# Convolution stage: taps accumulated in PSUM, moving averages on GpSimd, second memory's key slabs in two halves

### What is the reference?

```
h = rmsnorm(x);  u, a, b = split(h @ w_in)            # 512 + 512 + 512 columns
pooled = moving mean of u over 2, 4, 8, 16 tokens - u  # one window for each 128 channels
ya = (pooled @ pool_w) * pool_scale
cv = causal depthwise convolution of a * sigmoid(b), 31 taps, + bias
yb = silu(layernorm(cv));  x = x + concat(ya, yb) @ w_out
k_l, v_l = split(rmsnorm(mem) * g_l @ w_kv_l)          # layers l = 0, 1; 256 memory rows
```

### What does the change do?

- `whole` holds for `kv0` alone; `kv1` 0 to 3 are split and multiplied in two halves (`memory_keys`, three products a block, N = 256). `EARLY` is `kv1` 0 and 1, placed ahead of `kv0` 4.
- Taps write to a PSUM bank (5 or 6) and read it back; only a tile's last tap writes `cv` in SBUF.
- GpSimd makes the four windows, the pooled low halves and the low halves of `m1`; `m1_hi` takes the place of `u_pad`, so it is made after the fourth window.
- Two memory tiles share a bank, and one copy moves both.
- VectorE's and ScalarE's orders are rewritten to match; the layer norm's steps come one slab earlier.

```diff
@@ -63,7 +63,7 @@
-    return ORDER[n][0] == "kv0" or ORDER[n][0] == "kv1" and ORDER[n][1] < 4
+    return ORDER[n][0] == "kv0"
@@ -76,9 +76,9 @@
-EARLY = [AT["kv1", 4], AT["kv1", 5]]
+EARLY = [AT["kv1", 0], AT["kv1", 1]]
 LOADS = [_n for _n in range(NSLAB) if _n not in EARLY]
-LOADS[LOADS.index(WHOLE_SLABS[ROUND - 6]):LOADS.index(WHOLE_SLABS[ROUND - 6])] = EARLY
+LOADS[LOADS.index(WHOLE_SLABS[ROUND - 4]):LOADS.index(WHOLE_SLABS[ROUND - 4])] = EARLY
@@ -244,6 +244,7 @@
         cv = put("cv", [P, 4, T])
+        u_pad_at = here[0]
@@ -346,7 +347,7 @@
         m1 = at("m1", [P, DT, MEM], h_at + size([P, DT // 2, T]))
-        m1_hi = at("m1_hi", [P, DT, MEM], xa_at, f32r)
+        m1_hi = at("m1_hi", [P, DT, MEM], u_pad_at, f32r)
@@ -890,6 +891,37 @@
+            def pooled_low(g):
+                pool.wait_ge(poolhi_done, g + 1)
+                nc.gpsimd.tensor_tensor(pooled_lo[:, g, :], pooled[:, :], pooled_hi[:, g, :].bitcast(f32), SUB)\
+                    .then_inc(poollo_done, 1)
+            pool.wait_ge(pads_ready, 2)
+            pool.wait_ge(consts_done, 1)
+            for g, w in enumerate(WINDOWS):
+                pool.wait_ge(tile_free, TILE0["pc_in"] + 8 + g + 1)
+                src, n, bufs = u_pad[:, g, :], 1, [pool_a, pool_b]
+                wait(pool, pooled_ready, g)
+                while n < w:
+                    dst = bufs[0]
+                    link(nc.gpsimd.tensor_tensor(dst[:, 2 * n - 1:], src[:, 2 * n - 1:], src[:, n - 1:16 + T - n], ADD))
+                    src, n = dst, 2 * n
+                    bufs.reverse()
+                first = src[:, 16:16 + w]
+                link(nc.gpsimd.tensor_scalar(first, first, float(w), None, MUL))
+                link(nc.gpsimd.tensor_tensor(first, first, inv16[:, 0:w], MUL))
+                mean = bufs[0][:, 16:]
+                link(nc.gpsimd.tensor_scalar(mean, src[:, 16:], 1.0 / w, None, MUL))
+                if g:
+                    pooled_low(g - 1)
+                    pool.wait_ge(poollo_done, g)
+                nc.gpsimd.tensor_tensor(pooled[:, :], mean, u_pad[:, g, 16:], SUB).then_inc(pooled_ready, 1)
+            pooled_low(3)
+            for i in range(DT):
+                pool.wait_ge(m1_done, DT + i + 1)
+                nc.gpsimd.tensor_tensor(m1_lo[:, i, :], m1[:, i, :], m1_hi[:, i, :].bitcast(f32), SUB).then_inc(mem_lo, 1)
@@ -1087,7 +1119,12 @@
                     pe.wait_ge(mix_step, 4)
-                    turn_tiles(mem_nat, 4 + DT, 2, range(4 + 4 * s, 8 + 4 * s))
+                    pe.wait_ge(pre_done, 4 + 4 * s)
+                    for i in range(4):
+                        for t in range(2):
+                            m = nc.tensor.transpose(bank[(4, 7)[i // 2]][:, i % 2 * MEM + t * P:i % 2 * MEM + (t + 1) * P],
+                                                    mem_nat[:, t, (4 * s - 8 + i) * P:(4 * s - 7 + i) * P], ident[:, :])
+                        m.then_inc(pre_ready, 1)
@@ -1102,10 +1139,10 @@
-                n, m = AT[f"kv{layer}", s], (m0, m1)[layer]
+                n, m = AT[f"kv{layer}", s], m0
...
                 if s == 0:
-                    pe.wait_ge(m1_done if layer else m0_done, DT)
+                    pe.wait_ge(m0_done, DT)
@@ -1117,11 +1154,20 @@
+            def memory_keys(s):
+                n = AT["kv1", s]
+                pe.wait_ge(lo_done, splits_before(n) + 1)
+                if s == 0:
+                    pe.wait_ge(mem_lo, DT)
+                wh, wl = view(w_hi[pair_of(n)], DT, 256), view(w_lo[pair_of(n)], DT, 256)
+                for j in range(2):
+                    c = slice(j * P, (j + 1) * P)
+                    slab_tile("kv1", n, 2 * s + j, kv_place(16 + 2 * s + j), DT,
+                              lambda k: (wh[:, k, c], wl[:, k, c]), lambda k: (m1_hi[:, k, :], m1_lo[:, k, :]), free=False)
...
                 pe.wait_ge(lo_done, splits_before(n) + 1)
-                if s == 4:
-                    pe.wait_ge(mem_lo, DT)
@@ -1153,13 +1199,13 @@
             for s in range(4):
-                memory(1, s)
+                memory_keys(s)
...
                     mix_pooled((s, s + 1))
+            tiles_sum()
             memory_values(4)
-            tiles_sum()
-            memory_values(5)
-            memory_values(6, between=squares_sum)
+            memory_values(5, between=squares_sum)
+            memory_values(6)
@@ -1888,8 +1934,14 @@
                 kv_out(0, s)
-                if s in (1, 5, 7):
-                    window_hi({1: 1, 5: 2, 7: 3}[s])
+                if s in (0, 1, 2):
+                    window_hi(s + 1)
+                if s == 2:
+                    act.wait_ge(pooled_ready, 4)
+                    for i in range(DT):
+                        a(m1_hi[:, i, :], m1[:, i, :], ACT.Copy).then_inc(m1_done, 1)
+                if s in (5, 7):
+                    split(AT["kv1", (s - 5) // 2])
@@ -1898,23 +1950,21 @@
                 kv_out(1, s)
+                if s < 6:
+                    split(AT["kv1", s + 2])
...
                     pooled_out((0, 1))
-                    for i in range(DT):
-                        a(m1_hi[:, i, :], m1[:, i, :], ACT.Copy).then_inc(m1_done, 1)
...
                     pooled_out((2, 3))
-                if s in (1, 3, 4, 5):
-                    split(AT["kv1", {1: 4, 3: 5, 4: 6, 5: 7}[s]])
...
                     split(FIRST["pc_out"])
-                if s == 4:
+                if s == 3:
...
                         a(xc_square(i), cv[:, i, :], ACT.Square).then_inc(xc_sq, 1)
-                if s == 5:
+                if s == 4:
@@ -2302,20 +2352,6 @@
-            def window(g):
-                w, src, n = WINDOWS[g], u_pad[:, g, :], 1
-                bufs = [pool_a, pool_b]
-                while n < w:
-                    dst = bufs[0]
-                    link(tt(dst[:, 2 * n - 1:], src[:, 2 * n - 1:], src[:, n - 1:16 + T - n], ADD))
-                    src, n = dst, 2 * n
-                    bufs.reverse()
-                link(stt(src[:, 16:16 + w], src[:, 16:16 + w], float(w), inv16[:, 0:w], MUL, MUL))
-                wait(dve, poollo_done, g)
-                stt(pooled[:, :], src[:, 16:], 1.0 / w, u_pad[:, g, 16:], MUL, SUB).then_inc(pooled_ready, 1)
@@ -2324,8 +2360,6 @@
                     cp(prm[:, r - DT, c0:PROWS[r - DT]], b[:, c0:PROWS[r - DT]]).then_inc(pre_done, 1)
-                else:
-                    cp(memn[:, r - 4 - DT, :], b[:, 0:MEM]).then_inc(pre_done, 1)
@@ -2360,12 +2394,13 @@
                     k, i = todo.pop(0)
-                    src, o, w = glu[:, i, k:k + T], cv[:, i, :], param("conv_dw_w", 4 * k + i)
+                    src, acc, w = glu[:, i, k:k + T], bank[5 + i % 2][:, :], param("conv_dw_w", 4 * k + i)
                     if k == 0:
-                        m = ts(o, src, w, param("conv_dw_b", i), MUL, ADD)
+                        wait(dve, cv_ready, i - 1)
+                        m = ts(acc, src, w, param("conv_dw_b", i), MUL, ADD)
...
                         dve.wait_ge(conv_step, conv_at[(k - 1, i)])
-                        m = stt(o, src, w, o, MUL, ADD)
+                        m = stt(cv[:, i, :] if k == CK - 1 else acc, src, w, acc, MUL, ADD)
@@ -2384,8 +2419,10 @@
                 if s in (2, 3):
-                    for r in range(4 + 4 * s, 8 + 4 * s):
-                        pre_copy(r)
+                    for i in range(2):
+                        dve.wait_ge(pre_ready, 6 + 4 * s + 2 * i)
+                        t = 4 * s - 8 + 2 * i
+                        cp(memn[:, t:t + 2, :].rearrange("p a m -> p (a m)"), bank[(4, 7)[i]][:, :]).then_inc(pre_done, 2)
@@ -2410,17 +2447,19 @@
-            dve.wait_ge(pads_ready, 2)
             dve.wait_ge(tile_free, T0 + 12)
-            dve.wait_ge(consts_done, 1)
-            for s in range(8):
-                g = s // 2
-                if s % 2 == 0:
-                    window(g)
-                else:
-                    dve.wait_ge(poolhi_done, g + 1)
-                    low(pooled_lo[:, g, :], pooled[:, :], pooled_hi[:, g, :]).then_inc(poollo_done, 1)
-                conv(10)
+            conv(66)
+            split(AT["kv1", 0])
+            conv(22)
+            split(AT["kv1", 1])
+            conv(len(todo))
+            dve.wait_ge(cv_ready, 2)
+            dve.wait_ge(pooled_ready, 4)
+            tt(pool_a[:, 0:T], cv[:, 0, :], cv[:, 1, :], ADD).then_inc(ln_added, 1)
+            for i in (2, 3):
+                dve.wait_ge(cv_ready, i + 1)
+                dve.wait_ge(ln_added, i - 1)
+                tt(pool_a[:, 0:T], pool_a[:, 0:T], cv[:, i, :], ADD).then_inc(ln_added, 1)
@@ -2429,33 +2468,24 @@
             pooled_out((0, 1))
-            dve.wait_ge(cv_ready, 2)
-            tt(pool_a[:, 0:T], cv[:, 0, :], cv[:, 1, :], ADD).then_inc(ln_added, 1)
-            conv(6)
-            for i in range(DT):
-                dve.wait_ge(m1_done, DT + i + 1)
-                low(m1_lo[:, i, :], m1[:, i, :], m1_hi[:, i, :]).then_inc(mem_lo, 1)
```

(15 more changed lines are left out.)

### What did one profiled run look like?

One profiled execution on the slowest core, in us unless ns is written; L12 is line 12 of the kernel. 1 busy time (PEld: TensorE's weight loads), 2 busy tenths in 40 slices (PEclk: granted clock), 3 DMA queues, 4 the chain that ended last, 5 costly groups with the idle time before them and its releaser, 6 DMA issues.

```text
span 1689.1 us, 21156 instructions
## 1 busy us (share of the span) xinstructions
PE 1671.0 (99%) x8045; PEld 1368.0 (81%) x8045; DVE 1049.4 (62%) x1510; ACT 694.9 (41%) x1109; POOL 55.2 (3%) x79
## 2 busy tenths in 40 slices
PE   8999999999999999999999999999999999999998
PEld 7888888888888888886667888888888888887777
DVE  5799763575555542378975546655555776456775
ACT  7213543553333322245773354333332213155764
POOL 1000000000000000011000000000000000000051
PEclk9999999999999999999999999999999999999999
DMA  6272422132222232321104203232226742312111
GB/s 211 82 230 87 156 95 75 50 100 91 87 96 99 99 110 96 89 66 43 51 1 150 95 5 102 98 99 99 99 91 202 236 143 60 116 54 77 54 48 51
DMA packets 154295, 164.41 MB, mean 97 GB/s; under 512 B 2998, under 2 KB 150383, under 8 KB 153967
## 3 DMA queue, kind: packets, MB, share of 16 engines
q1 hardware_dynamic: 153408, 162.51, 29.7%
q0 software_dynamic: 336, 0.53, 0.2%
q10 hardware_dynamic: 479, 0.39, 0.1%
HBM read 160.01 MB, written 3.15 MB: 97 GB/s over the span
## 4 chain that ended last, share of the span: by engine, by line
PE 91%; DVE 5%; ACT 3%; issue 1%; DMA 0%; SPq 0%; DVEq 0%; ACTq 0%
PE bank L966 89%; ACT xa_p L1727 1%; PE bank L1411 1%; DVE w_lo L2252 1%; DMA x_nat<-in_x_dram 0%; DVE nmax L2758 0%; PE bank L1677 0%; DVE mla_pT_b L2770 0%; ACT w_hi L1727 0%; DVE h_lo L2252 0%; ACT mla_p L1727 0%; DVE fb L2838 0%; PE bank L1036 0%; PE bank L1713 0%; DVE xa_pT_lo L2252 0%
## 5 line engine op out<-in xcount | busy, mean ns | idle before, releaser
L966 PE MATMUL bank<-h_hi,w_hi 128*128 128x512 f32 x1472 | 578.4, 393 | 1.8 <-DVE w_lo L2252 1.8
L966 PE MATMUL bank<-h_hi,w_lo 128*128 128x512 f32 x1472 | 573.3, 389 | 0.0
L966 PE MATMUL bank<-h_lo,w_hi 128*128 128x512 f32 x1472 | 573.0, 389 | 0.0
L2252 DVE TENSOR_TENSOR w_lo<-w_raw,w_hi 128x2048 fp32r<-128x2048 f32 (+3 forms) x133 | 278.3, 2097 | 231.3 <-ACT w_hi L1727 230.9
L1727 ACT ACTIVATE w_hi<-w_raw 128x2048 fp32r<-128x2048 f32 (+4 forms) x145 | 239.3, 1659 | 387.0 <-PE bank L966 381.3
L966 PEld LDWEIGHTS bank<-h_hi,w_hi 128*128 128x128 f32 x1472 | 276.1, 188 | 63.4 <-issue 5.1
L966 PEld LDWEIGHTS bank<-h_hi,w_lo 128*128 128x128 f32 x1472 | 276.1, 188 | 58.5
L966 PEld LDWEIGHTS bank<-h_lo,w_hi 128*128 128x128 f32 x1472 | 276.2, 188 | 57.9 <-issue 1.2
L966 PE MATMUL bank<-g_hi,w_hi 128*128 128x512 f32 x352 | 137.5, 391 | 0.0
L966 PE MATMUL bank<-g_hi,w_lo 128*128 128x512 f32 x352 | 137.0, 389 | 0.0
L966 PE MATMUL bank<-g_lo,w_hi 128*128 128x512 f32 x352 | 137.0, 389 | 0.0
(11 more groups left out here) (375 smaller groups left out, 2051.1 us busy)
## 6 DMA issues: line engine op xcount, KB each, us to landing
w_raw<-in_ffn_w_up_dram SPq DMA_DIRECT2D x44, 1024.0 KB, 5.1
w_raw<-in_ffn_w_down_dram SPq DMA_DIRECT2D x16, 1024.0 KB, 5.2
w_raw<-in_w_in_dram SPq DMA_DIRECT2D x13, 1024.0 KB, 5.3
w_whole<-in_xa_wkv_dram SPq DMA_DIRECT2D x12, 1024.0 KB, 5.5
ada_w<-in_w_ada_dram SPq DMA_DIRECT2D x12, 1024.0 KB, 7.7
w_raw<-in_xa_wq_dram SPq DMA_DIRECT2D x8, 1024.0 KB, 5.2
w_raw<-in_xa_wo_dram SPq DMA_DIRECT2D x8, 1024.0 KB, 5.2
w_raw<-in_pc_w_in_dram SPq DMA_DIRECT2D x6, 1024.0 KB, 5.3
```

The lines of the kernel that those rows point to most:

```text
L966: return nc.tensor.matmul(o, w, v, start=start, stop=stop, **kw)
L2252: return tt(lo_, v, hi.bitcast(f32), SUB)
```

### How long did it take before?

| | |
|---|---|
| Time, median of 3 runs (range) | 1692.17 us (1690.25 to 1695.38) |
| The profiled execution, its own time | 1690.81 us |
| Span of that execution in the trace | 1689.1 us |
| Busy: TensorE, VectorE, ScalarE, GpSimd | 1671.0, 1049.4, 694.9, 55.2 us |
| The stage of the change | about 60 to 200 us |

### What was expected?

TensorE was taken as the bound: halves -5.0, stalls +6.3 and +3.4, slab 7 +0.9, pc_out -1.0 make +4.6 us; with 0.3 for the clock +4.9, a median of 1697.1 us (0.29% more), range 1688 to 1703.

### Did it help?

Change in run time: +0.43%.

| | before | after |
|---|---|---|
| Time, median (range) | 1692.62 us (1689.21 to 1695.38) | 1699.76 us (1697.12 to 1700.05) |
| Ratio | | 1.0043, 95% interval 1.0033 to 1.0053 |
| Span in the trace | 1689.1 us | 1697.4 us |
| From the first kv0 matmul to the first of pc_out | 193.54 - 81.75 = 111.79 us | 200.12 - 83.36 = 116.76 us |

A forecast was written before the change was run, and what follows sets the result against it.

### What carries over to other kernels?

Where one engine's queue has a fixed order and a deadline in it, count what stands ahead of the deadline, not how much the engine has to do: VectorE had less work than before, and the order of its taps and splits alone cost 6.3 us. A change that frees TensorE's time (here 5 us) also brings all its requests forward; go through each later deadline with the new times, then put the splits where they are just early enough, and hand one to an engine that idles. And before two-input work is laid beside GpSimd, look at where its inputs lie.

### What did the runs show of the hardware?

- A 128x512 VectorE operation with two fp32 tensors has the same pace with the second tensor and the target in SBUF or in PSUM: 6.71 and 6.68 us for ten. One with a single tensor does not: a first tap lasted 0.50 us in SBUF and 0.76 in PSUM (half of 0.99 and 1.52).
- Beside GpSimd the two-input operation with both in SBUF went from 0.66 to 1.11 us in the mean, and to about 1.2 where GpSimd was busy nearly all the time; with one in PSUM it stayed at 0.66. VectorE lost 68% in the mean, GpSimd's low halves 65% (9.11 against 5.52 us for eight): both went slower, neither stood still.
- On GpSimd the one-input scaling of 128x512 (1.49 us) was slower than the two-input additions (1.05 to 1.39).
- The clock's fall is neither of one length nor certain. Behind 6.20 us of idle time TensorE was at the 1.2 GHz level for 6.8 us in all three profiles of the changed kernel, and this began while it still idled; at 3.09 us again 6.8 us (0.64 and 0.67 over 5 us each). The idle time of 2.52 us near 800 us stands in every profile of the two kernels: 3.4 us at the low level lay at it in both of the kernel before and in two of the changed one, and none in the third. Behind a single idle 1.04 to 1.58 us in the stage it stayed at 2.4 GHz, but behind 0.95 and 1.07 us close together it fell (3.4 us). Filling an idle stretch can move the fall to a place where it costs more.
